# Attention scores of the second block as stacked fp32r products, and the norm chain of the last pair one step earlier

### Which function is being tuned?

```python
def hybrid_layer(x, mem, norm_g, w_in, w_out, mem_norm_g, w_mem_kv, qk_g):
    h = rms_norm(x, norm_g)
    proj = jnp.einsum('btd,de->bte', h, w_in)
    ...
    qa = rope(rms_norm(to_heads(a_q, N_HEADS_MOBA), qk_g[0]))
    ka = rope(rms_norm(to_heads(a_k, N_HEADS_MOBA), qk_g[1]))
    oa = from_heads(moba_attention(qa, ka, to_heads(a_v, N_HEADS_MOBA)))
    ...
    y = jnp.concatenate([oa * jax.nn.silu(a_g), ob * jax.nn.silu(b_g), om * jax.nn.silu(m_g)], axis=-1)
    return x + jnp.einsum('bte,ed->btd', y, w_out)
...
        s_own = jnp.einsum('bhqd,bhkd->bhqk', qc, own_k).astype(jnp.float32) * scale
        s_own = jnp.where(k_pos[None, :] <= q_pos[:, None], s_own, -jnp.inf)
```

### Which lines change?

A head's score block becomes two full-height fp32r matmuls: the stationary operand (qs) holds the high part of the query on the head's own 64 rows and its low part on the other 64; the moving operand is the key's high part on both halves (kh), then the key's low part on the head's rows and zeros on the others (kl). DVE writes qs and kl, ACT writes kh. This holds for stages gi = 2 to 6 of each layer; the last pair and the memory heads keep plain fp32. The scores of such a stage wait for a new semaphore, stacked, in place of hn_out. In stage gi = 6 several operations of the last pair's norm chain (rotate, mean, head_ms, root_guess, head_root) come a step earlier or in another order, and in the last stage the copies of the values (value_copies) come a step earlier. The product of the two low parts is left out, as it is in the projections.

```diff
@@ -280,6 +280,10 @@
         mh_hi = sb("mh_hi", [P, KB, 256], F32R, over)
         over.close()
         pt = sb("pt", [P, 2, TB, T], F32, two)
+        over = ExitStack()
+        qs = sb("qs", [P, 2, T], F32R, over)
+        kh = sb("kh", [P, 2, T], F32R, over)
+        over.close()
         mh_lo = sb("mh_lo", [P, KB, 256], F32R, two)
         vm = sb("vm", [P, 2, 2, 2, P], F32, two)
         xs = sb("xs", [P, 2, T], F32, two)
@@ -326,6 +330,7 @@
         eps = cst[:, NC - 1:NC]
 
         half_r = sb("half_r", [P, P], F32R)
+        kl = sb("kl", [P, 2, T], F32R)
 
         def weights(u):
 
@@ -406,6 +411,8 @@
         hn_guess = sem("hn_guess")
         hn_lo = sem("hn_lo")
         hn_out = sem("hn_out")
+        k_high = sem("k_high")
+        stacked = sem("stacked")
         v_in = sem("v_in")
         v_tr = sem("v_tr")
         v_thi = sem("v_thi")
@@ -798,6 +805,11 @@
             def scores(stage, u):
                 b, w = stage.block(u), slice(0, stage.widths[u])
                 c = slice(P * b, P * b + P)
+                if not (stage.memory or stage.last):
+                    for h in range(2):
+                        pe.matmul(ps[:, h, w], qs[:, h, c], kh[:, h, w], start=True, stop=False)
+                        mm = pe.matmul(ps[:, h, w], qs[:, h, c], kl[:, h, w], start=False, stop=True)
+                    return mm
                 for h in range(2):
                     r = slice(64 * h, 64 * h + 64)
                     if stage.memory:
@@ -823,8 +835,10 @@
                 unit = lagged(here, before, s, 0)
                 if unit:
                     stage, u = unit
-                    if s == 0 and not here.memory:
+                    if s == 0 and here.last:
                         pe.wait_ge(hn_out, GROUPS * here.l + here.gi + 1)
+                    elif s == 0 and not here.memory:
+                        pe.wait_ge(stacked, (GROUPS - 3) * here.l + here.gi - 1)
                     if u and stage.memory:
                         pe.wait_ge(t_exp, stage.u0 + u)
                     elif not stage.memory:
@@ -921,11 +935,11 @@
                     if s == 0:
                         pe.wait_ge(hn_in, 2 * G + 1)
                         pieces(p_gv, 0, 6, halves[0])
+                        mean(0)
                     if s == 1:
-                        mean(0)
-                        pieces(p_gv, 0, 6, halves[1])
                         pe.wait_ge(hn_ms, 2 * G + 1)
                         mean(1)
+                        pieces(p_gv, 0, 6, halves[1])
                     if s == 2:
                         pe.wait_ge(hn_in, 2 * G + 2)
                         pieces(p_gv, 1, 4, range(3)).then_inc(h_part, 1)
@@ -1378,6 +1392,13 @@
                 if s == 0:
                     key_out(here.l, here.gi + 1)
                     split(BASE2 + LAYER2_PANELS * here.l + 2 * here.gi + 4, 0)
+                if s == 6:
+                    act.wait_ge(hn_out, GROUPS * here.l + here.gi + 2)
+                    for h in range(2):
+                        r = slice(64 * h, 64 * h + 64)
+                        for to in range(2):
+                            ins = act.activation(kh[64 * to:64 * to + 64, h, :], qk[r, 1, :], ACT.Copy)
+                    ins.then_inc(k_high, 1)
                 if not here.memory and s == 4:
                     value_copies(here)
                 if s == 3:
@@ -1406,11 +1427,11 @@
                     if s == 0:
                         key_out(here.l, here.gi + 1)
                     if s == 1:
+                        root_guess(here)
+                    if s == 2:
                         split(BASE2 + LAYER2_PANELS * here.l + 2 * here.gi + 4, 0)
-                    if s == 2:
-                        root_guess(here)
                 if here and here.last:
-                    if s == 1:
+                    if s == 0:
                         value_copies(before)
                     if s == 2:
                         second_split(here.l, here.gi)
@@ -1616,6 +1637,8 @@
                         dve.tensor_tensor(memn[:, k, :], memn[:, k, :], mem_rstd[:], ALU.mult)
                     for z in (vp, vm):
                         dve.memset(z[:], 0.0)
+                    for h in range(2):
+                        dve.memset(kl[64 - 64 * h:128 - 64 * h, h, :].bitcast(F32), 0.0)
                     dve.drain()
                     memory_norm(0)
                 update(lambda i: (panel_done, p0 + FFN_PANELS) if i == KB - 1 else (out_ready, o0 + i + 1),
@@ -1848,6 +1871,14 @@
                     head_ms(2 * (GROUPS * here.l + here.gi + 1) + 1, 1, 7)
                 if s == 6:
                     head_norm(T, (-0.125, 1.0), qk)
+                    dve.drain()
+                    for h in range(2):
+                        r = slice(64 * h, 64 * h + 64)
+                        dve.tensor_copy(qs[r, h, :], qk[r, 0, :])
+                    dve.drain()
+                    for h in range(2):
+                        r = slice(64 * h, 64 * h + 64)
+                        remainder(qs[64 - 64 * h:128 - 64 * h, h, :], qk[r, 0, :], qs[r, h, :])
                 unit = lagged(here, before, s, LAG_ATT)
                 if unit:
                     sum_reciprocal(*unit)
@@ -1857,6 +1888,11 @@
                     dve.scalar_tensor_tensor(out=y[:, 6:8, :], in0=slope[:], scalar=1.0, in1=y[:, 6:8, :],
                                              op0=ALU.add, op1=ALU.mult).then_inc(gated, 1)
                 if s == STEPS - 1:
+                    dve.wait_ge(k_high, (GROUPS - 3) * here.l + here.gi)
+                    for h in range(2):
+                        r = slice(64 * h, 64 * h + 64)
+                        ins = remainder(kl[r, h, :], qk[r, 1, :], kh[r, h, :])
+                    ins.then_inc(stacked, 1)
                     gate_product(here)
                 if here.l == 0 and here.gi in (2, 3) and s % 2:
                     k = TB * (here.gi - 2) + s // 2
@@ -1865,8 +1901,8 @@
                 produce(s)
 
             def fast_step(here, before, s, produce):
-                if here and not here.last and s == 2:
-                    head_ms(2 * (GROUPS * here.l + here.gi + 1) + 1, 1, 7)
+                if here and not here.last and s == 1:
+                    head_ms(2 * (GROUPS * here.l + here.gi + 1), 0, 7)
                 unit = lagged(here, before, s, LAG_ATT)
                 if unit:
                     sum_reciprocal(*unit)
@@ -1920,15 +1956,15 @@
                 def fast(s):
                     if s == 0:
                         square_low(0)
+                        rotate(0)
                     if s == 1:
                         square_low(1)
-                        head_ms(2 * G, 0, 7)
-                        rotate(0)
+                        head_ms(2 * G + 1, 1, 7)
+                        rotate(1)
                     if s == 2:
+                        head_root(G, T)
                         gate_in_place()
-                        rotate(1)
                     if s == 3:
-                        head_root(G, T)
                         head_norm(T, (-0.125, 1.0), qk)
                 return step if more else fast
 
```

### Where does the old version spend its time?

How to read it: one execution, slowest core, us unless ns; L and a number is a source line. 1 busy time by engine, 2 the same in 40 slices (tenths; PEclk the granted TensorE clock), 3 DMA queues, 4 the chain that set the end, 5 groups by cost and what they waited for, 6 DMA issues and landing times.

```text
span 2461.4 us, 29903 instructions
## 1 busy us (share of the span) xinstructions
PE 2419.1 (98%) x10934; PEld 1918.2 (78%) x10934; DVE 1191.8 (48%) x1821; ACT 984.8 (40%) x1529; POOL 1127.2 (46%) x828
## 2 busy tenths in 40 slices
PE   9999999999999999999999999999999999999998
PEld 7888888678888888888888678888888676776766
DVE  6444116664555105555015665555126766566563
ACT  5333223553222224222223554222125677457773
POOL 5455445344545545545445334554445232352324
PEclk9999999999999999999999999999999999999999
DMA  4222223222222222222223122222233222122222
GB/s 177 102 87 100 103 88 120 82 69 101 88 102 98 90 103 90 98 102 87 101 103 119 69 72 100 97 90 102 101 122 108 82 86 69 69 92 84 83 67 86
DMA packets 37961, 233.18 MB, mean 95 GB/s; under 512 B 5232, under 2 KB 5360, under 8 KB 11376
## 3 DMA queue, kind: packets, MB, share of 16 engines
q1 hardware_dynamic: 36432, 226.51, 26.8%
q10 hardware_dynamic: 1440, 5.45, 0.6%
HBM read 223.55 MB, written 2.10 MB: 92 GB/s over the span
## 4 chain that ended last, share of the span: by engine, by line
issue 56%; POOL 42%; POOLq 1%; DMA 1%; ACT 0%; SPq 0%; ACTq 0%
POOL w_lo L471 42%; POOLq L481 0%; DMA x_sb<-in_x 0%; POOLq L485 0%; DMA raw<-in_stream 0%; ACT h_hi L1064 0%; ACT w_hi L1021 0%; SPq L434 0%; POOLq L231 0%; ACT sq L1060 0%; SPq L435 0%; ACT w_hi L1077 0%; ACT hraw L1060 0%; SPq L440 0%; ACTq L1025 0%
## 5 line engine op out<-in xcount | busy, mean ns | idle before, releaser
L471 POOL TENSOR_TENSOR w_lo<-raw,w_hi 128x512 fp32r<-128x512 f32 x824 | 1127.0, 1400 | 1333.6 <-ACT w_hi L1021 1322.9
L493 PE MATMUL ps<-h_hi,w_hi 128*128 128x512 f32 x2304 | 916.6, 398 | 4.6 <-DVE h_lo L1505 3.6
L495 PE MATMUL ps<-h_hi,w_lo 128*128 128x512 f32 x2304 | 898.5, 390 | 0.0
L494 PE MATMUL ps<-h_lo,w_hi 128*128 128x512 f32 x2304 | 897.8, 390 | 0.0
L1021 ACT ACTIVATE w_hi<-raw 128x1024 fp32r<-128x1024 f32 x410 | 411.6, 1052 | 1165.2 <-PE ps L495 1161.8
L493 PEld LDWEIGHTS ps<-h_hi,w_hi 128*128 128x128 f32 x2304 | 433.1, 188 | 101.7 <-issue 7.4
L495 PEld LDWEIGHTS ps<-h_hi,w_lo 128*128 128x128 f32 x2304 | 432.8, 188 | 92.4
L494 PEld LDWEIGHTS ps<-h_lo,w_hi 128*128 128x128 f32 x2304 | 433.3, 188 | 90.9 <-issue 4.1
L493 PE MATMUL ps<-hid_hi,w_hi 128*128 128x512 f32 x704 | 273.9, 389 | 0.0
L494 PE MATMUL ps<-hid_lo,w_hi 128*128 128x512 f32 x704 | 273.9, 389 | 0.0
L495 PE MATMUL ps<-hid_hi,w_lo 128*128 128x512 f32 x704 | 273.9, 389 | 0.0
(11 more groups left out here) (255 smaller groups left out, 2028.9 us busy)
## 6 DMA issues: line engine op xcount, KB each, us to landing
raw<-in_stream SPq DMA_DIRECT2D x205, 1024.0 KB, 4.9
hraw<-xs SPq DMA_DIRECT2D x96, 64.0 KB, 2.0
x_sb<-in_x SPq DMA_DIRECT2D x4, 512.0 KB, 7.6
out_x<-x_sb SPq DMA_DIRECT2D x8, 256.0 KB, 6.4
raw<-in_stream SPq DMA_DIRECT2D x4, 256.0 KB, 6.9
mem_sb<-in_mem ACTq DMA_DIRECT2D x1, 1024.0 KB, 4.9
rec_sb<-in_recip ACTq DMA_DIRECT2D x2, 512.0 KB, 4.2
memn<-in_mem ACTq DMA_DIRECT2D x1, 1024.0 KB, 5.0
```

Of the source, the lines that this page charges most:

```text
L471: gp.tensor_tensor(w_lo[:, s, c], raw[:, s, c], w_hi[:, s, c].bitcast(F32), ALU.subtract).then_inc(lo_split, 1)
L493: pe.matmul(dst, l_hi, r_hi, start=first, stop=False)
L494: pe.matmul(dst, l_hi, r_lo, start=False, stop=False)
L495: return pe.matmul(dst, l_lo, r_hi, start=False, stop=last)
```

### What were the times without the change?

| | before |
|---|---|
| time, median of 3 | 2463.36 us |
| profiled execution: its time, its span | 2463.26 us, 2461.4 us |
| PE busy | 2419.1 us (98%) |
| DVE, ACT, POOL busy | 1191.8, 984.8, 1127.2 us |
| granted TensorE clock, mean | 0.997 |
| score matmuls of the pairs (qk), busy | 15.4 + 11.1 + 8.4 + 5.9 us for widths 512, 384, 256, 128 |
| PE idle before score matmuls of the pairs | 11.4 us |

### What was predicted before the run?

PE is busy nearly the whole span, so only what it executes and waits for counts. Cheaper scores -6.5, new waits +17.5, earlier chain -10 gave about +1 us; with overlapping waits 2462 us, range 2452 to 2471.

### Did it help?

Run time stayed within half a per cent, up by 0.42%.

The changed kernel takes 2473.49 us (median of 6, 2471.97 to 2476.37) against 2463.93 us (median of 6) for the kernel before: ratio 1.0042, 95% interval 1.0031 to 1.0052, slower by 0.4%. The forecast was 2462 us with a range of 2452 to 2471. The profiled execution took 2476.37 us, its span is 2474.6 us, 13.2 us over the span of before.

The account below looks back on a forecast made before the run.

Parts of the forecast that it names:

- this wait: Four stages per layer after a pair stage: first scores wait 1.9 us or more for operands; 15 to 20 us lost.
- Cheaper scores save 4 to 9 us: Score blocks on PE: four 128-column fp32r matmuls take about 0.24 us, not 0.42; 0.15 to 0.3 saved per block, 40 blocks.
- The memory stage has more room: Operand preparation around the memory stage: more room than in the pair stages, so no loss entered.
- The wait of 5.3 us for qk ends before PE comes: Last pair: earlier chain and value copies remove waits of 5.3 and 1.8 us per layer, about 2 given back; 10 net.
- Waits partly overlap: Whole sum: the waits partly overlap with others, so about +1 us was put at 2462 us, no change that matters.

### Why was the prediction wrong?

The forecast was 2462 us; the kernel took 2473.5, 9.6 more than before. The main cause of the loss: the first scores of four pair stages in each layer wait for operands that are prepared in series behind qk, 17.2 us in eight waits of 2.1 to 2.2 us. With the same stacked matmuls but no low parts to prepare, these waits vanish and the kernel takes 2457.5 us; with plain matmuls behind the full preparation they stay, 17.3 us, and it takes 2476.7. The prediction named this wait and priced it at 15 to 20 us, which was right. The steps that failed are terms beside it: the saving of the cheaper scores was put at 6.5 us and is 3.3, the memory stage was put at no loss and lost 2.7, and 2.4 us were taken off the sum for an overlap that did not happen. A stretch at half clock behind some waits was not in the sum at all.

- "Cheaper scores save 4 to 9 us", entered as 6.5. With plain scores in the changed kernel's place it took 3.3 us more, so they save 3.3 us. Two errors. First, four fp32r matmuls of 128 columns do not run at the pitch of 512 (0.06 us for each 128 columns), which was assumed openly: in a steady run their starts are 0.11 us apart, the same as for 256 columns (0.11 to 0.12). A 128-wide block takes 0.50 us from its first start to the transposes in the changed kernel, and 0.39 in the kernel without low parts, where nothing holds it up; in plain fp32 it took 0.42. The forecast had 0.24. Plain fp32 on 64 rows had been cheap already: the two heads' scores took 0.42, 0.64 and 0.85 us at 128, 256 and 384 columns, 0.21 for each further 128 columns, where four fp32r matmuls at full height need 0.23 even at their best, the pitch of 0.23 us for 512 columns. Second, a part of what the wider blocks save is given back. From the start of the 256-wide block to that of the 384-wide one the changed kernel takes 0.41 us less than before, from there to the 512-wide one 0.23 less. But then the transposes in step 6 wait for ACT, which from 2336.14 to 2343.14 us works without a gap through exponentials, value copies, a table load, the norm's guess and the scaling of the probabilities, and is not made faster by cheaper scores; the wait there went from 0.42 to 0.72 us per stage.
- "The memory stage has more room", entered as no loss. Its qk was ready 5.5 us ahead of PE. But the two subtractions and two copies were put on DVE in front of the scaling of the probabilities (att), and the transposes waited 1.1 us for it; that scaling and other work of the stage in turn held up the last subtraction, so that kl was ready only at 2250.45 and the next stage's scores started at 2250.51, 0.52 us behind the matmul before them instead of 0.32. Its last step grew from 3.97 to 5.34 us, 2.7 us over two layers. Room ahead of one consumer was read as room for all that DVE serves.
- "The wait of 5.3 us for qk ends before PE comes", with 2 us per layer given back, net 10 us. The moved chain and the earlier value copies alone made the kernel before 8.9 us faster, so the sum was nearly right, but in part by luck. The waits account for 5.2 us of it: 5.4 of the 10.5 us for qk stayed (6.7 in the changed kernel), and the mean waited 4.1 us for the low square, the 2 us per layer that were expected. Most of the rest came from the clock, which the prediction did not mention: in the profiled execution of the kernel before, PE worked at a granted clock of 0.50 for about 4.4 and 6.3 us behind its two waits of 5.3 us, and with the chain moved alone for 3.4 us behind one of its two waits of 2.7 us. What I had not seen for the wait that stayed: moving the split of a weight panel behind the root on ACT moved POOL's low parts as well. In the changed kernel they run from 2403.47 to 2409.36, over the last norm step on DVE, which took 2.97 us for its two operations instead of 1.29:

```profile
2403.47 5.89 POOL L478 TENSOR_TENSOR w_lo<-raw,w_hi 128x512 fp32r<-128x512 f32 x4 [29.28 <-ACT w_hi L1035]
```

```profile
2405.25 2.97 DVE L1802 SCALAR_TENSOR_TENSOR qk<-xs,guess 128x512 f32<-128x512 f32 x2
```

In the kernel with the chain move alone the same two took 2.68 us, with plain scores in the changed kernel 2.64 in the same layer. In the kernel before and in the one with stacked scores alone, where POOL has finished its low parts 8.7 us before this step begins, they took 1.29. The Trainium skill (SBUF — State Buffer, section "SBUF: two separate sides") says that DVE operations with two inputs in SBUF and GpSimd operations that read SBUF share a port pair under an exclusive lock; these durations agree. No run took this overlap away from the moved chain, so its 1.4 to 1.7 us per layer are read from the traces and not isolated.
- "Waits partly overlap", entered as 2.4 us off the sum, which stood at 2464.4 and became 2462. They did not overlap. Stretches at half clock cost on top: in the profiled execution the granted clock fell to 0.50 for about 3.4 us after two of the eight waits, which made those stages 1.6 us longer each, and once in the first block, 1.7 us, after a wait that the kernel before has too. So a wait of 2.2 us can cost 3.8.

Sum by what was measured: the eight stages gi = 2 to 5 of the two layers grew by 14.6 us without the half clock (17.2 for the waits, 2.4 for the grown waits in step 6, less the 5.0 that this leaves for cheaper scores), the memory stages by 2.7, the last pair's stretch shrank by 8.9: +8.4. The medians say 9.6; that the other 1.2 us are stretches at half clock is an estimate, borne out by the 13.2 us of the profiled execution, which holds three that the kernel before does not.

### What carries over to other kernels?

An engine that is 98% busy is not sped up by cheaper instructions if their operands are made in series just ahead of their use: count from the producer's last operation to the consumer's start (here 2.07 us) and compare it with the whole preparation (4.28). Count the other work of the preparing engine too, which the new operations delay. Splitting into high and low parts costs full-length operations on each half of the partitions, and a product over 64 rows in plain fp32 may be as cheap as two fp32r ones at full height. When two changes come as one, time them apart: here one was worth -8.9 us and the other cost 20.1.

### What did the runs show of the hardware?

- fp32r at 128 columns with a stationary operand loaded for each matmul has a pitch of 0.11 us in a steady run, the same as at 256; where four of them follow a matmul of 512 columns without a pause, the second starts 0.06 us after the first. 384 columns have 0.17 to 0.18, 512 columns 0.23.
- Operations on 64 partitions take as long as on 128: a DVE subtraction 0.69 us on either, an ACT copy of 64x512 0.64 (2.54 for four) where ACT's passes over 128x512 in the same stretch take 0.58 to 0.71.
- A standstill of 2.2 us on PE was followed by about 3.4 us at 1.2 GHz in two of eight cases and by none in the others. After the standstill of 5.3 us ahead of the second layer's last pair, the kernel before ran at 0.50 for 3.2 us and at a mean of 0.67 for the next 4.8, which makes about 6.4 us at 1.2 GHz and 3.2 us lost; after the shorter wait of 3.3 us in its place the changed kernel had 0.67 over 3.5 us and 0.78 over 2.5, about 3.4 us at 1.2 GHz. A part of what the earlier chain gained is this. The Trainium skill (TensorE: Matmul & The Clock Gate, Part 1) describes a clock gate with these two levels that the engine's activity sets. The trace agrees on the levels, 0.50 and 1.00, and on the fall after a standstill; that equal standstills of 2.2 us end in a fall twice and not six times is seen here and not explained by any run. The six times of the changed kernel lie at 2472.0, three at 2473.4 to 2473.5 and two at 2476.3 to 2476.4; steps of this size fit such stretches more or less, but only the profiled execution shows where they lay.
